# One kernel, one change: modulation products moved from TensorE to VectorE, and dependent attention steps spread by one more unit

## The chip, the cores and the metric

The kernel runs on one core of a Trainium2 chip. The metric is device time in microseconds (us) of one execution; three timed runs of the kernel before have a median of 2785.83 us (2782.52 to 2786.37). The profile is one further execution of 2782.78 us.

## The reference

Two transformer blocks, one after the other, on 256 tokens of width 2048, all in float32:

```
# first block (c is one vector of 2048, silu(c) scales and shifts everything)
mod = silu(c) @ w_ada + b_ada                     # 2048 x 12288
sh1, sc1, gt1, sh2, sc2, gt2 = split(mod, 6)
h = rms_norm(x, g_norm1) * (1 + sc1) + sh1
proj = h @ w_in                                    # q, k, v of 8 heads; cq, ckv, k_pe
a_out = subln(differential_attention(norm(q), norm(k), v, lam, rel_bias))
b_out = latent_attention(norm(cq) @ w_q_b, norm(ckv) @ w_kv_b, k_pe)
x = x + gt1 * (concat(a_out, b_out) @ w_out)
h2 = rms_norm(x, g_norm2) * (1 + sc2) + sh2
x = x + gt2 * ((silu(h2 @ w_gate) * (h2 @ w_up)) @ w_down)
# second block: one wide projection, a causal convolution, forgetting attention, gates,
# squared-relu feed-forward, a last norm
```

## The kernel before

Nothing is kept in bfloat16: every weight matrix is loaded as float32 and split into a high part (`w_hi`, made by ScalarE) and a low part (`w_lo`, VectorE subtracts the high part from the raw weights, line 1479). A **unit** is half a weight load: 12 matmuls of 128x512 on TensorE (line 529: high x high, low x high, high x low for two row chunks and two token tiles). All weights arrive by SyncE's queue in loads of 1 MB into four slots of `raw`; a load may start when the load four places before it has been used up. ScalarE and VectorE split three units ahead of TensorE (`AHEAD`).

Between the weight loads stand 96 loads of `w_ada` (numbered a, 0 to 95; the string `ORDER` says where). Four of them make one group of 512 columns of `mod`. Ten loads of `w_ada` come first, then two or three after each weight load, later one. Loads 0 to 31 are the groups of sh1 and sc1, which the first projection needs. A load of `w_ada` is used in one of two ways, chosen by `on_pe`:

- **on TensorE** (a below 80, before): `part_sums` multiplies the load with `silu(c)` in four matmuls into one PSUM bank (line 544; the profile shows eight rows a load), and VectorE then copies or adds the bank to the tile `part` (lines 1517 and 1519);
- **on VectorE** (a from 80 on): `part_products` multiplies the raw load by one column of `silu(c)` at a time, four instructions in a chain that adds up in `part` (line 1504 for the first of a group, line 1506 for the others).

When a group's four loads are in, `part_columns` lets TensorE sum `part` over its partitions (line 553) and VectorE adds the bias into `mcol` (lines 1533 and 1536). `modulation(u)` lists, for each unit u, which loads (`part`), sums (`columns`) and rows (`row`) come after it; TensorE, VectorE and ScalarE all follow that list in their own program order.

The first projection runs in 24 units (u = 0 to 23) over four quarters q of x's chunks. Each quarter waits for its part of x: VectorE's `mcol`, then ScalarE's scaling (line 1121), then VectorE's split into `actT_hi` and `actT_lo` (lines 1695 and 1696), in `modulated(q)`. Before that, x is turned and scaled by 1/rms on TensorE (`normT`, line 596).

All later work between units (norms of q and k, heads, transposes) is put down in `window(v)`, where v = u - 24. For each unit it lists steps, and every engine does its own share of a step after that unit: `qk` (squares, and VectorE's sums), `qkN` (VectorE, after GpSimd's 1/rms), `qkT` (TensorE's transposes, line 585), `lat0`, `lat0N`, `lat0T` the same for the latent part, and for each head h `da` (logits, bias and maximum), `daE` (exponentials on ScalarE), `daW` (weights on VectorE), `db` (transposes), `dc` (times v), `dcN` (norm) and `dd` (turned into the mixed activations). The head steps are placed by lags:

```python
for s, lag in (("dd", 8), ("dcN", 6), ("dc", 5), ("db", 4), ("daW", 2), ("da", 1), ("daE", 1)):
    if v >= lag and (v - lag) % 6 == 0 and (v - lag) // 6 < H:
        todo.append((s, (v - lag) // 6))
```

Every engine works through its instructions in program order: what stands behind a waiting instruction waits too.

Of the kernel before, what the change touches and what calls it, by code (L numbers as in the profile page):

```python
# [16 lines left out]
DC = D // P  # L17
# [6 lines left out]
H = 8  # L24
# [49 lines left out]
GT2 = 5 * D // NW  # L74


def on_pe(a):

    return a < 80


def modulation(u):

    def products(v):

        after = [0, 1] if v == 0 else [v // DU + 1]
        return [LOADS_A.index(k) for j in after if v % DU == 0 and 0 <= j < len(LOADS_W) - 1
                for k in range(LOADS_W[j] + 1, LOADS_W[j + 1])]  # L90
    events = [("row", a // 4) for a in products(u - 2) if a % 4 == 3 and ADA[a // 4] >= GT2] if u >= 2 else []
    if u >= 1:
        events += [("columns", a // 4) for a in products(u - 1)[-1:] if a % 4 == 3]
    for a in products(u):
        if a % 4 == 0 and a - 1 in products(u):
            events.append(("columns", a // 4 - 1))
        events.append(("part", a))
    return events
# [42 lines left out]
def build(nc, A, out, scr_bias, scr_x):  # L141
    ctx = ExitStack()
    with ctx:
# [170 lines left out]
        def window(v):  # L314


            todo = {-5: [("qk", 0)], -4: [("qkN", 0)], -3: [("qk", 2), ("qkT", 0)], -2: [("qkN", 2)],
                    -1: [("qkT", 2), ("v", 4)], 7: [("qk", 1)], 8: [("qkN", 1)], 10: [("qkT", 1)], 15: [("qk", 3)],
                    16: [("qkN", 3)], 18: [("qkT", 3)], 23: [("v", 5)]}.get(v, [])
            w = v - 24  # L320
            if w == 7:
                todo.append(("lat0",))
            if w == 8:
                todo.append(("lat0N",))
            if w == 10:
                todo.append(("lat0T",))
# [14 lines left out]

            for s, lag in (("dd", 8), ("dcN", 6), ("dc", 5), ("db", 4), ("daW", 2), ("da", 1), ("daE", 1)):
                if v >= lag and (v - lag) % 6 == 0 and (v - lag) // 6 < H:
                    todo.append((s, (v - lag) // 6))
            return todo
# [154 lines left out]
        def _(pe):  # L500
# [87 lines left out]

            def normT():

                pe.wait_ge(diag_ready, L.next("diag"))
                for k in range(0, DC, 2):
                    b, _ = wait_bank()
# [42 lines left out]

            def four_parts(n_):

                for r in range(4):
                    part_sums(4 * n_ + r)  # L640
                part_columns(n_)
            four_parts(0)
            pe.wait_ge(x_in, 16)
            normT()
            four_parts(1)
            cols_of(1, NROW2)

            pe.wait_ge(bias_in, 16)
            for n_ in range(6):
                b, _ = wait_bank()  # L650
                pe.matmul(bank[b][:, :], mirror, biasW[:, n_ * NW:(n_ + 1) * NW], start=True, stop=True) \
                    .then_inc(bank_full[b], 1)
            part_sums(8)
            part_sums(9)
            fills = {}
# [323 lines left out]
        def _(act):  # L979
# [131 lines left out]
            x_sums()  # L1111
            skip_banks(2 + 5)
            for k in range(0, DC, 2):
                bank_to(xT[:, k:k + 2, :].rearrange("p k s -> p (k s)"))
            skip_banks(5 + 1)

# [8 lines left out]
            for n_ in range(6):  # L1125
                bank_to(biasW[:, n_ * NW:(n_ + 1) * NW])
            skip_banks(2)
            act.wait_ge(lam_sum, 1)
# [335 lines left out]
        def _(dve):  # L1464
# [205 lines left out]

            def four_parts(n_):

                for r in range(4):
                    part_sums(4 * n_ + r)
                part_columns(n_)
            four_parts(0)
            diagonal(inv_rms())
            see_banks(8)
            four_parts(1)
            b = next_bank()  # L1680
# [19 lines left out]
            bias_fills = [(m % 2, m // 2 + 1) for m in (L.n["bank"] - 2, L.n["bank"] - 1)]  # L1700
            part_sums(8)
            part_sums(9)
            for _ in range(AHEAD):
# [515 lines left out]
```

## Time and profile before

| | before |
|---|---|
| timed runs, median (lowest to highest) | 2785.83 us (2782.52 to 2786.37) |
| profiled execution, its time / its span | 2782.78 us / 2781.0 us |
| TensorE busy | 2651.3 us, 95% |
| VectorE busy | 1611.0 us, 58% |
| ScalarE busy | 1160.0 us, 42% |
| DMA moved | 562.15 MB, 202 GB/s over the span |
| chain of waits that ended last | TensorE 83%, VectorE 8%, DMA 3%, ScalarE 2% |

The span is what the engines' records cover. The chain of waits follows the last instruction back to what released it, step by step. Matmul ends are modelled, so a busy TensorE is not always a TensorE at its peak; the granted clock, 1.00 for 2.4 GHz and 0.50 for 1.2 GHz, says how fast it could go in a stretch. The stretches used below begin at the first matmul of a unit: unit 18 at 165.7 us, unit 24 at 200.5, unit 52 at 335.1, unit 68 at 410.6.

### The profile page before, as it was taken

What the parts mean: (1) busy time and instruction counts of PE and PEld (TensorE: products, weight loads), DVE (VectorE), ACT (ScalarE), POOL (GpSimd) and SP (SyncE); (2) the same over time, 40 slices, a digit from 0 to 9 for tenths busy, and PEclk for the clock granted to TensorE, in tenths of its full rate; (3) what the DMA queues carried; (4) which work ended last, traced back from release to release, by engine and by line L of the source; (5) the groups of instructions that cost most, each with busy time, mean ns of one, the idle gap of its engine ahead of it and who ended that gap; (6) DMA issues with size and microseconds to landing.
All of it is one profiled execution on the core that took longest, in us unless ns stands there. A gap on an engine that the chain in (4) does not pass through costs nothing.

```text
span 2781.0 us, 33249 instructions
## 1 busy us (share of the span) xinstructions
PE 2651.3 (95%) x12222; PEld 2108.5 (76%) x12222; DVE 1611.0 (58%) x1781; ACT 1160.0 (42%) x1456; POOL 55.5 (2%) x84
## 2 busy tenths in 40 slices
PE   5899878989999999999999999999999999999997
PEld 2556665667888888888788877888788888888886
DVE  2455566566777555556855445456555655656565
ACT  2223343344433444444544445444444444444443
POOL 1010001000000000000000000000000000000000
PEclk9999988999999999999999999999999999999999
DMA  8886655656777655555465543566555565555553
GB/s 288 335 324 225 230 186 198 197 181 223 244 244 243 195 189 190 194 190 183 167 217 182 197 166 118 197 207 201 170 196 192 185 193 185 194 182 183 195 194 107
DMA packets 279248, 562.15 MB, mean 202 GB/s; under 512 B 9090, under 2 KB 13428, under 8 KB 278268
## 3 DMA queue, kind: packets, MB, share of 16 engines
q1 hardware_dynamic: 277072, 549.25, 58.9%
q0 software_dynamic: 1712, 9.64, 1.1%
q10 hardware_dynamic: 380, 2.13, 0.2%
q8 instruction: 54, 0.88, 0.1%
q14 instruction: 30, 0.25, 0.0%
HBM read 556.77 MB, written 4.21 MB: 202 GB/s over the span
## 4 chain that ended last, share of the span: by engine, by line
PE 83%; DVE 8%; DMA 3%; ACT 2%; issue 2%; POOL 1%; DVEq 0%; SPq 0%; POOLq 0%; ACTq 0%
PE acc L529 75%; DMA raw<-in_w_ada 2%; DVE w_lo L1479 2%; PE bank L544 2%; PE bank L585 2%; DVE part L1506 2%; DMA raw<-in_w_in 1%; PE bank L553 1%; POOL rstd L1411 1%; PE bank L596 1%; DVE part L1519 1%; ACT w_hi L998 1%; PE bank L733 1%; ACT probs L1195 0%; PE acc L724 0%
## 5 line engine op out<-in xcount | busy, mean ns | idle before, releaser
L1479 DVE TENSOR_TENSOR w_lo<-raw,w_hi 128x1024 fp32r<-128x1024 f32 x852 | 1037.7, 1225 | 830.3 <-ACT w_hi L998 797.6
L998 ACT ACTIVATE w_hi<-raw 128x1024 fp32r<-128x1024 f32 x852 | 900.9, 1060 | 1099.9 <-PE acc L529 967.3
L529 PE MATMUL acc<-w_hi,actT_hi 128*128 128x512 f32 (+1 forms) x2240 | 884.0, 395 | 6.2 <-DVE actT_lo L1585 3.1
L529 PE MATMUL acc<-w_lo,actT_hi 128*128 128x512 f32 (+1 forms) x2240 | 874.2, 390 | 0.0
L529 PE MATMUL acc<-w_hi,actT_lo 128*128 128x512 f32 (+1 forms) x2240 | 873.8, 390 | 0.0
L529 PEld LDWEIGHTS acc<-w_hi,actT_hi 128*128 128x128 f32 x2240 | 424.0, 189 | 125.6 <-issue 33.7
L529 PEld LDWEIGHTS acc<-w_hi,actT_lo 128*128 128x128 f32 x2240 | 423.5, 189 | 88.0
L529 PEld LDWEIGHTS acc<-w_lo,actT_hi 128*128 128x128 f32 x2240 | 423.9, 189 | 84.3
L529 PE MATMUL acc<-w_hi,mixT_hi 128*128 128x512 f32 (+1 forms) x1152 | 455.9, 396 | 5.4 <-DVE mixT_lo L1575 5.4
L529 PE MATMUL acc<-w_hi,mixT_lo 128*128 128x512 f32 (+1 forms) x1152 | 449.0, 390 | 0.0
L529 PE MATMUL acc<-w_lo,mixT_hi 128*128 128x512 f32 (+1 forms) x1152 | 448.6, 389 | 0.0
L529 PEld LDWEIGHTS acc<-w_hi,mixT_hi 128*128 128x128 f32 x1152 | 217.9, 189 | 65.1 <-issue 15.2
L529 PEld LDWEIGHTS acc<-w_hi,mixT_lo 128*128 128x128 f32 x1152 | 217.5, 189 | 44.7
L529 PEld LDWEIGHTS acc<-w_lo,mixT_hi 128*128 128x128 f32 x1152 | 217.9, 189 | 42.2
L544 PE MATMUL bank<-raw,ccol 128*32 128x512 f32 x640 | 96.7, 696 | 29.1 <-DMA raw<-in_w_ada 20.1
L1936 DVE TENSOR_TENSOR x_res<-x_res,acc 128x1024 f32<-128x1024 f32 x68 | 83.1, 1221 | 33.2 <-PE acc L529 33.2
L585 PE MATMUL bank<-cst,work 128*128 128x128 f32 x356 | 50.6, 281 | 19.4 <-DVEq L1522 8.3
L544 PEld LDWEIGHTS bank<-raw,ccol 128*32 128x32 f32 x640 | 14.8, 115 | 69.1 <-issue 41.2
L585 PEld LDWEIGHTS bank<-cst,work 128*128 128x128 f32 x356 | 42.3, 144 | 29.2 <-DVE work L1725 6.5
L1519 DVE TENSOR_TENSOR part<-part,bank 128x512 f32<-128x512 f32 x60 | 41.2, 686 | 40.1 <-PE bank L544 37.4
L553 PEld LDWEIGHTS bank<-ones,part 128*128 128x128 f32 x192 | 27.7, 220 | 33.0 <-DVE part L1519 26.8
L1936 DVE TENSOR_TENSOR wide<-wide,acc 128x1024 f32<-128x1024 f32 x36 | 44.0, 1221 | 14.5 <-PE acc L529 14.5
(245 smaller groups left out, 1121.3 us busy)
## 6 DMA issues: line engine op xcount, KB each, us to landing
raw<-in_w_ff SPq DMA_DIRECT2D x128, 1024.0 KB, 5.1
raw<-in_w_in SPq DMA_DIRECT2D x108, 1024.0 KB, 5.1
raw<-in_w_ada SPq DMA_DIRECT2D x96, 1024.0 KB, 6.0
raw<-in_w_gate SPq DMA_DIRECT2D x44, 1024.0 KB, 5.1
raw<-in_w_up SPq DMA_DIRECT2D x44, 1024.0 KB, 5.2
raw<-in_w_down SPq DMA_DIRECT2D x44, 1024.0 KB, 5.0
raw<-in_w_out SPq DMA_DIRECT2D x16, 1024.0 KB, 5.0
raw<-in_w_mix_out SPq DMA_DIRECT2D x16, 1024.0 KB, 5.0
```

Of the source, the lines that this page charges most:

```text
L529: last_mm = pe.matmul(acc[p][:, t, 0:width], act[x][:, k0 + c, t * P:(t + 1) * P], w[:, u % SPL, c * NW:c * NW + width], start=first and c ...
L544: ins = pe.matmul(bank[b][32 * c:32 * c + 32, :], ccol[:, 4 * (a % 4) + c, :], raw[:, ld % RAW, c * NW:(c + 1) * NW], start=True, stop=True)
L553: ins = pe.matmul(bank[b][:, j:j + 1], part[:, j * P:(j + 1) * P], ones[:, 0:1], start=True, stop=True)
L585: ins = pe.transpose(bank[b][:, j * P:(j + 1) * P], src_of(j), ident)
L596: ins = pe.matmul(bank[b][:, (2 * c + t) * P:(2 * c + t + 1) * P], x_res[:, t, (k + c) * P:(k + c + 1) * P], diag[:, t, :], start=True, st ...
L733: ins = pe.matmul(bank[b][:, 0:S], v[:, k, h * P:(h + 1) * P], attT[:, k, :], start=(k == 0), stop=(k == 1))
L998: act.activation(w_hi[:, u % SPL, :], raw[:, ld % RAW, (u % DU) * 1024:(u % DU + 1) * 1024], ACT.Copy) \
L1411: pool.tensor_tensor(slot, slot, half[:, 0:n], ALU.pow).then_inc(rstd_ready, 1)
L1479: dve.tensor_tensor(w_lo[:, u % SPL, :], raw[:, ld % RAW, (u % DU) * 1024:(u % DU + 1) * 1024], w_hi[:, u % SPL, :].bitcast(F32), ALU.subt ...
L1506: ins = dve.scalar_tensor_tensor(out=part[:, :], in0=src, scalar=ccol[:, k, 0:1], in1=part[:, :], op0=ALU.mult, op1=ALU.add)
L1519: ins = dve.tensor_tensor(part[:, :], part[:, :], bank[b][:, :], ALU.add)
L1936: link(dve.tensor_tensor(dst[:, :, g * NW:(g + 1) * NW], dst[:, :, g * NW:(g + 1) * NW], acc[g % 2][:, :, :], ALU.add))
```

## The change

Three edits, made in each engine's program alike:

1. `on_pe(a)` is true for a from 32 to 79 only. The 32 loads of sh1 and sc1 go through `part_products` on VectorE; their matmuls and bank additions are gone.
2. In the prologue, TensorE turns x in two halves (`normT(0, DC // 2)` and `normT(DC // 2, DC)`), between which loads of `w_ada` that stand on TensorE would be multiplied; VectorE makes the diagonal of 1/rms after the second load and not after the first group.
3. Steps of `window` are set further apart: `qkN` two units after `qk`, `qkT` one (before the first head) or two units after `qkN`, the same for `lat0`; for heads, `daE` one unit after `da`, `db` to `dcN` one unit later, `dd` two; heads 4 to 7 begin one unit earlier than the pattern of six. From u = 24 on, `columns` follows two units after the group's last load and not one, and `row` three and not two.

```diff
 def on_pe(a):
-    return a < 80
+    return 32 <= a < 80
...
-    events = [("row", a // 4) for a in products(u - 2) if a % 4 == 3 and ADA[a // 4] >= GT2] if u >= 2 else []
-    if u >= 1:
-        events += [("columns", a // 4) for a in products(u - 1)[-1:] if a % 4 == 3]
+    last = [a for v in (u - 1, u - 2) if v >= 0 and (v < 22) == (v == u - 1) for a in products(v)[-1:] if a % 4 == 3]
+    events = [("row", a // 4) for a in products(u - 3) if a % 4 == 3 and ADA[a // 4] >= GT2] if u >= 3 else []
+    events += [("columns", a // 4) for a in last]
...
-            todo = {-5: [("qk", 0)], -4: [("qkN", 0)], -3: [("qk", 2), ("qkT", 0)], -2: [("qkN", 2)],
-                    -1: [("qkT", 2), ("v", 4)], 7: [("qk", 1)], 8: [("qkN", 1)], 10: [("qkT", 1)], 15: [("qk", 3)],
-                    16: [("qkN", 3)], 18: [("qkT", 3)], 23: [("v", 5)]}.get(v, [])
+            todo = {-5: [("qk", 0)], -3: [("qkN", 0), ("qk", 2)], -2: [("qkT", 0)], -1: [("qkN", 2), ("v", 4)],
+                    0: [("qkT", 2)], 7: [("qk", 1)], 9: [("qkN", 1)], 11: [("qkT", 1)], 15: [("qk", 3)],
+                    17: [("qkN", 3)], 19: [("qkT", 3)], 23: [("v", 5)]}.get(v, [])
...
-            if w == 8:
+            if w == 9:
                 todo.append(("lat0N",))
-            if w == 10:
+            if w == 11:
                 todo.append(("lat0T",))
...
-            for s, lag in (("dd", 8), ("dcN", 6), ("dc", 5), ("db", 4), ("daW", 2), ("da", 1), ("daE", 1)):
-                if v >= lag and (v - lag) % 6 == 0 and (v - lag) // 6 < H:
-                    todo.append((s, (v - lag) // 6))
+            for s, lag in (("dd", 10), ("dcN", 7), ("dc", 6), ("db", 5), ("daW", 3), ("daE", 2), ("da", 1)):
+                for h in range(H):
+                    if v - lag == 6 * h - h // 4:
+                        todo.append((s, h))
```

The prologue on TensorE:

```diff
-            four_parts(0)
+            parts(0, 4)
+            part_columns(0)
             pe.wait_ge(x_in, 16)
-            normT()
-            four_parts(1)
+            normT(0, DC // 2)
+            parts(4, 6)
+            normT(DC // 2, DC)
+            parts(6, 8)
+            part_columns(1)
```

And on VectorE:

```diff
+            def parts(*a_):
+                for a in a_:
+                    (part_sums if on_pe(a) else part_products)(a)
-            four_parts(0)
-            diagonal(inv_rms())
-            see_banks(8)
-            four_parts(1)
+            dve.wait_ge(c_ready, 1)
+            parts(0, 1)
+            diagonal(inv_rms())
+            parts(2, 3)
+            part_columns(0)
+            L.n["bank"] += 4
+            parts(4, 5)
+            L.n["bank"] += 4
+            parts(6, 7)
+            part_columns(1)
```

How the change moves instructions on VectorE, at two places. The first is the start of the projection: the split of unit 3, then what follows units 0 and 1 (loads a = 10 to 13 and the sum of the group 8 to 11), up to the splits of the next two units. Before:

```order
L1479 TENSOR_TENSOR w_lo<-raw,w_hi 128x1024
L1519 TENSOR_TENSOR part<-part,bank 128x512 x2
L1533 TENSOR_TENSOR mcol<-bank,cols 128x4
L1517 COPY part<-bank 128x512
L1519 TENSOR_TENSOR part<-part,bank 128x512
L1479 TENSOR_TENSOR w_lo<-raw,w_hi 128x1024 x2
```

And with the change:

```order
L1491 TENSOR_TENSOR w_lo<-raw,w_hi 128x1024
L1518 SCALAR_TENSOR_TENSOR part<-raw,ccol,part 128x512 x8
L1545 TENSOR_TENSOR mcol<-bank,cols 128x4
L1516 TENSOR_SCALAR part<-raw,ccol 128x512
L1518 SCALAR_TENSOR_TENSOR part<-raw,ccol,part 128x512 x7
L1491 TENSOR_TENSOR w_lo<-raw,w_hi 128x1024 x2
```

Four short instructions on banks became sixteen on the raw loads, between the same splits.

The second is the first head, units 25 to 28: the bias and maximum of head 0 (lines 1814 and 1819 before), its weights (1824 to 1830), the last two bank additions of a group, and the group's sum (`mcol`). Before:

```order
L1814 SCALAR_TENSOR_TENSOR probs<-acc,wide 128x2x256 x2
L1819 TENSOR_REDUCE nmx<-probs 128x4
L1479 TENSOR_TENSOR w_lo<-raw,w_hi 128x1024
L1824 RECIPROCAL rr<-rs 128x4
L1825 TENSOR_SCALAR rr<-rr,lam 128x2
L1827 TENSOR_SCALAR probs<-probs,rr 128x256 x2
L1830 SCALAR_TENSOR_TENSOR att<-probs,rr 128x256 x2
L1519 TENSOR_TENSOR part<-part,bank 128x512 x2
L1479 TENSOR_TENSOR w_lo<-raw,w_hi 128x1024
L1533 TENSOR_TENSOR mcol<-bank,cols 128x4
```

And with the change:

```order
L1830 SCALAR_TENSOR_TENSOR probs<-acc,wide 128x2x256 x2
L1835 TENSOR_REDUCE nmx<-probs 128x4
L1491 TENSOR_TENSOR w_lo<-raw,w_hi 128x1024
L1531 TENSOR_TENSOR part<-part,bank 128x512 x2
L1491 TENSOR_TENSOR w_lo<-raw,w_hi 128x1024
L1840 RECIPROCAL rr<-rs 128x4
L1841 TENSOR_SCALAR rr<-rr,lam 128x2
L1843 TENSOR_SCALAR probs<-probs,rr 128x256 x2
L1846 SCALAR_TENSOR_TENSOR att<-probs,rr 128x256 x2
L1491 TENSOR_TENSOR w_lo<-raw,w_hi 128x1024
L1545 TENSOR_TENSOR mcol<-bank,cols 128x4
```

The weights of the head went behind the bank additions and behind one more split, and the group's sum behind a further one.

## Rows read from the trace of the kernel before

**Rows 1.** Busy time by stretch: span, TensorE, its weight loads, VectorE, ScalarE, GpSimd, clock, DMA.

```profile
15.50:155.00 139.50, 109.57 (x572) 62.86 (x573) 52.42 (x74) 38.74 (x51) 1.82 (x3) 0.94 0.88 322
165.70:200.50 34.80, 30.44 (x153) 19.23 (x152) 19.65 (x20) 10.81 (x13) 8.10 (x4) 0.90 0.84 308
200.50:335.10 134.60, 121.44 (x610) 83.79 (x609) 78.59 (x117) 51.04 (x101) 10.66 (x12) 0.94 0.68 237
335.10:410.60 75.50, 62.41 (x350) 46.96 (x350) 48.94 (x85) 29.59 (x69) 5.75 (x12) 0.86 0.61 195
```

**Rows 2.** TensorE in order of time, prologue: start, length, [idle before, releaser].

```profile
15.50 1.94 PE L544 MATMUL bank<-raw,ccol 128*32 128x512 f32 x8 [5.83 <-DMA raw<-in_w_ada]
23.29 1.93 PE L544 MATMUL bank<-raw,ccol 128*32 128x512 f32 x8 [5.85 <-DMA raw<-in_w_ada]
```

**Rows 3.** VectorE groups by shape: busy, mean ns | idle before.

```profile
L1506 DVE SCALAR_TENSOR_TENSOR part<-raw,ccol,part 128x512 f32<-128x512 f32 x60 | 45.1, 751 | 1.7
...
L1519 DVE TENSOR_TENSOR part<-part,bank 128x512 f32<-128x512 f32 x60 | 41.2, 686 | 40.1 <-PE bank L544 37.4
...
L1517 DVE COPY part<-bank 128x512 f32<-128x512 f32 x20 | 13.8, 690 | 39.4 <-PE bank L544 39.1
...
L1504 DVE TENSOR_SCALAR part<-raw,ccol 128x512 f32<-128x512 f32 x4 | 1.9, 482 | 0.0
```

**Rows 4.** VectorE in order of time, four products of one load and the next split.

```profile
680.27 3.11 DVE L1506 SCALAR_TENSOR_TENSOR part<-raw,ccol,part 128x512 f32<-128x512 f32 x4
683.50 2.36 DVE L1479 TENSOR_TENSOR w_lo<-raw,w_hi 128x1024 fp32r<-128x1024 f32 x2
```

**Rows 5.** VectorE in order of time, prologue and first projection.

```profile
69.80 1.23 DVE L1479 TENSOR_TENSOR w_lo<-raw,w_hi 128x1024 fp32r<-128x1024 f32 x1 [5.33 <-ACT w_hi L998]
...
94.52 0.69 DVE L1695 CAST actT_hi<-xT 128x1024 fp32r<-128x1024 f32 x1 [2.20 <-ACT xT L1121]
...
154.41 0.69 DVE L1519 TENSOR_TENSOR part<-part,bank 128x512 f32<-128x512 f32 x1 [0.17 <-PE bank L544]
```

**Rows 6.** Waits of VectorE from 15.5 to 155 us: total, times, longest.

```profile
DVE mcol L1533 <- PE bank L553: 8.2, 5, 2.0
DVE actT_hi L1695 <- ACT xT L1121: 5.4, 3, 2.2
```

**Rows 7.** TensorE in order of time: first matmuls of units 24 and 28, and what follows.

```profile
200.52 0.48 PE L529 MATMUL acc<-w_hi,actT_hi 128*128 128x512 f32 x1
...
203.44 1.92 PE L544 MATMUL bank<-raw,ccol 128*32 128x512 f32 x16
...
221.69 0.77 PE L529 MATMUL acc<-w_hi,actT_hi 128*128 128x512 f32 x1
...
226.55 0.60 PE L585 MATMUL bank<-cst,att 128*128 128x128 f32 x4
```

**Rows 8.** TensorE in order of time, waits where steps are moved.

```profile
219.97 1.87 PE L553 MATMUL bank<-ones,part 128*128 128x1 f32 x8 [2.76 <-DVE part L1519]
...
250.94 0.63 PE L585 MATMUL bank<-cst,work 128*128 128x128 f32 x4 [1.39 <-DVE mixT_lo L1575]
...
289.70 0.63 PE L585 MATMUL bank<-cst,work 128*128 128x128 f32 x4 [2.27 <-DVEq L1522]
...
334.23 1.05 PE L553 MATMUL bank<-ones,part 128*128 128x1 f32 x8 [2.83 <-DVE part L1519]
...
362.01 0.63 PE L585 MATMUL bank<-cst,work 128*128 128x128 f32 x4 [2.35 <-DVE mixT_lo L1575]
...
408.90 1.87 PE L553 MATMUL bank<-ones,part 128*128 128x1 f32 x8 [5.61 <-DVE part L1519]
```

**Rows 9.** VectorE in order of time, between unit 26 and unit 28.

```profile
215.33 1.23 DVE L1479 TENSOR_TENSOR w_lo<-raw,w_hi 128x1024 fp32r<-128x1024 f32 x1 [3.09 <-ACT w_hi L998]
...
218.40 1.51 DVE L1519 TENSOR_TENSOR part<-part,bank 128x512 f32<-128x512 f32 x2
```

**Rows 10.** Waits of TensorE from 480 to 840 us.

```profile
PE bank L553 <- DVE part L1506: 2.0, 3, 0.8
```

More of the change, by code:

```diff
@@ L587, in turn, with normT @@
                 return b, m
-            def normT():
-                pe.wait_ge(diag_ready, L.next("diag"))
-                for k in range(0, DC, 2):
+            def normT(first=0, last=DC):
+                if first == 0:
+                    pe.wait_ge(diag_ready, L.next("diag"))
+                for k in range(first, last, 2):
                     b, _ = wait_bank()
@@ L635, in _, with parts @@
             pe.wait_ge(const_set, 3)
[L637 to L641, printed above, removed]
-            four_parts(0)
-            pe.wait_ge(x_in, 16)
-            normT()
-            four_parts(1)
+            def parts(a0, a1):
+                for a in range(a0, a1):
+                    if on_pe(a):
+                        part_sums(a)
+            parts(0, 4)
+            part_columns(0)
+            pe.wait_ge(x_in, 16)
+            normT(0, DC // 2)
[3 more added lines that the diff above has]
+            part_columns(1)
             cols_of(1, NROW2)
@@ L652, in _ @@
                     .then_inc(bank_full[b], 1)
-            part_sums(8)
-            part_sums(9)
+            parts(8, 10)
             fills = {}
@@ L1111, in _, with skip_parts @@
             x_sums()
-            skip_banks(2 + 5)
+            def skip_parts(a0, a1):
+                skip_banks(sum(on_pe(a) for a in range(a0, a1)))
+            skip_banks(2 + 1)
+            skip_parts(0, 4)
             for k in range(0, DC, 2):
                 bank_to(xT[:, k:k + 2, :].rearrange("p k s -> p (k s)"))
-            skip_banks(5 + 1)
+                if k == DC // 2 - 2:
+                    skip_parts(4, 6)
+            skip_parts(6, 8)
+            skip_banks(1 + 1)
             def modulated(q):
@@ L1126, in _ @@
                 bank_to(biasW[:, n_ * NW:(n_ + 1) * NW])
-            skip_banks(2)
+            skip_parts(8, 10)
             act.wait_ge(lam_sum, 1)
@@ L1669, in _ @@
             dve.sem_inc(bank_free[b], 1)
[L1671 to L1675, printed above, removed]
-            four_parts(0)
-            diagonal(inv_rms())
-            see_banks(8)
-            four_parts(1)
+            def parts(*a_):
[3 more added lines that the diff above has]
+            parts(0, 1)
+            diagonal(inv_rms())
+            parts(2, 3)
[5 more added lines that the diff above has]
+            part_columns(1)
             b = next_bank()
@@ L1700, in _ @@
             bias_fills = [(m % 2, m // 2 + 1) for m in (L.n["bank"] - 2, L.n["bank"] - 1)]
-            part_sums(8)
-            part_sums(9)
+            parts(8, 9)
             for _ in range(AHEAD):
```

## The prediction, made before the change was run

> **What bounds the kernel now.** I read the profile in this order: the table of engines and the chain of waits (TensorE bounds the kernel as a whole), then busy time by stretch, to see where it does not, then the single waits of the stretches that the change touches. What lies behind unit 68 or so keeps its order, but for sums one unit later, so only four stretches matter.
>
> From 15.5 to 155 us (the prologue's products up to load 31) the loads decide: DMA is busy 88% of the time, while VectorE works 52.4 of 139.5 us [rows 1]. TensorE waits for loads from the first product on [rows 2]. Its own 109.6 us there are stretched by half-clock time and are not what ends last.
>
> From unit 18 to unit 24 (34.8 us), DMA is at 84% and TensorE at 87%. From unit 24 to 52 (134.6 us) and from 52 to 68 (75.5 us) DMA falls to 68% and 61%, and TensorE decides, in two ways [rows 1]. It idles, and after idling it runs at half clock: the granted clock is 0.94 and 0.86. A unit takes 2.9 us at full clock and 4.9 behind a wait (from its first matmul to what follows) [rows 7]. So what these stretches can give back is idle time plus (1 - clock) x stretch: 4.4 + 3.5 = 8 us for units 18 to 24, 13.2 + 8.1 = 21 for 24 to 52, 13.1 + 10.6 = 24 for 52 to 68.
>
> **The change, part by part.** *Products to VectorE.* Of such a load VectorE's chain of four takes 3.11 us, 3.23 with the gap to the next instruction [rows 4]; a group's first load has one 482 ns instruction for one of 751 [rows 3], so 2.96. Eight groups: 8 x (2.96 + 3 x 3.23) = 101 us come. Eight copies of 690 ns and 24 additions of 686 [rows 3] go: 22 us. VectorE's work up to load 31 becomes 52 + 101 - 22 = 131 us, and it does not come back to back. What stays idle:
> - load 1 lands at 23.3 us [rows 2]; load 0, there at 15.5, is done at 18.5: 5 us;
> - the second weight load lets VectorE go on at 69.8 us [rows 5], and it could have begun near 65.5: 4 us (two products and two splits behind the turn of x, which ends at about 57);
> - sums of a group: five cost 8.2 us now [rows 6]; in the seven that stand before load 31 there is nothing else in VectorE's queue, and TensorE meets them at half clock, so 2 us each: 14;
> - ScalarE's scaling of x between `mcol` and the split: 5.4 us, as now [rows 5, 6].
>
> That is 131 + 28 = 159 us; gaps between single instructions make it 161. It was 139.5, the last addition being at 154.4 [rows 5]: **+22 us**. VectorE takes the loads' place as the bound: 3.2 us a load of `w_ada`, where DMA, which moves 322 GB/s at 88% busy [rows 1], would need 2.9 if it were full; for a weight load VectorE has 2.4 us of splits [rows 4], and the waits above come on top. SyncE's queue keeps its order and waits for VectorE as now; four slots of about 3 us each are longer than a load takes to land, so loads stay ahead.
>
> What TensorE loses, 256 rows of line 544, is worth nothing here: it waits for VectorE instead of the loads. And it pays once more: units 16 and 17 stand behind the last sum of a group in its order, and the first runs at half clock, 2 us [rows 7]. **Unit 18 comes 24 us late**; bounds 17 (sums cost what they cost now, no gaps) and 32 (each sum and each turn of x 1 us more).
>
> *x in two halves.* No product of the prologue is left on TensorE, so nothing goes between the halves: 0. The diagonal now stands behind load 1 in VectorE's queue, some 27 us; the first group's sum, in front of the turns on TensorE, is about 2 us later than now. The second group's products hide that, and if they did not it is 2 us, within the bounds above.
>
> *Steps set apart.* VectorE's queue shows why TensorE waits: after unit 26 the split of a coming unit waits 3.1 us for ScalarE, which does the exponentials of head 0 first; behind it stand the head's weights, and only behind those, at 218.4, the two bank additions [rows 9] for which the group's sum on TensorE waits 2.8 us [rows 8]. With `daE` one unit later the split goes first; with `daW` one later the additions stand ahead of it; with `columns` one unit later there is a unit of 2.9 us [rows 7] besides. That wait should go. The same holds for the sum at 334.2 (2.8 us). The transposes of qk groups at 250.9 and 289.7 wait 1.4 and 2.3 us for VectorE's norm and its banks [rows 8], and get a unit more twice. After each of the four TensorE runs at half clock; together they and their half clock are most of the 21 us of units 24 to 52. I take **-16**; bounds -8 (only the two sums) and -21 (all).
>
> In units 52 to 68 the latent transposes (362.0, 2.4 us) get the same help. The sum at 408.9 waits 5.6 us [rows 8]; a unit more, there a narrow one, covers about half. VectorE is at 49 of 75.5 us there [rows 1], so its queue has less room. Half of 24: **-12**; bounds -4 and -18.
>
> In units 18 to 24 the first qk transposes get a unit more, but three loads in two units keep DMA near its limit: **-5** of 8; bounds -2 and -6.
>
> In the feed-forward part sums wait three times, 2.0 us together [rows 10]; a unit more removes it: **-2**; bounds 0 and -3. Rows of gates come a unit later and are used far behind: 0. GpSimd's queue takes the norms in the order of `window`; a norm's sums now come two units before its use, so GpSimd makes nobody wait.
>
> *The sum.* 24 - 5 - 16 - 12 - 2 = **-11 us**, against the profiled execution's own 2782.8: 2771.8. That execution lies 3 us below the median of the runs shown, so a median should lie near 2774.
>
> **A rule that speaks otherwise.** The 751 ns are the mean of 60 instructions of the same shape, on the same tiles [rows 3], and I take them. The Trainium skill, page "VectorE: DVE Perf Modes", section "The TRN2 errata", gives 58 cycles plus one per element at 0.96 GHz for an instruction from SBUF to SBUF, an estimate of 594 ns for 512 elements. By it a load would cost some 0.8 us less and the 32 loads 25 us, and the sum would be near -36. The trace disagrees, with its mean of 751.
>
> **The rivals.**
>
> *The prologue's loss stays, and VectorE's queue eats the rest (slower).* Place: units 31 to 43. With `qk` kept at v = 7 and heads kept at six units, unit 31 now holds three of VectorE's steps (sums of qk, norm of head 0, bias of head 1) and unit 33 two long ones (norm of qk, weights of head 1). If these run past the unit they stand in, transposes and sums wait again, each followed by half clock, and only half of the 35 us comes: 24 - 17 = +7, 2790 on this execution, 2793 for a median. It is slower by over 5.6 us as soon as less than 18 of the 35 come. For it: VectorE's idle time is waits for others, which spreading steps does not shorten. Against: it works 79 of 134.6 us from unit 24 to 52 [rows 1].
>
> *Half clock lasts.* TensorE now idles through most of the prologue. Now, one wait of 2.8 us is enough for a unit of 4.9 [rows 7, 8]. If it stays at half clock from unit 17 to 23, seven units at 2 us more are +14: 2786, 2789 for a median, no change. The Trainium skill, page "TensorE: Matmul & The Clock Gate", part "The HAM clock gate", says the same of idling: half rate is the default and activity releases it. Against: every unit behind such a wait is followed by one at full clock here.
>
> *Products are cheaper than their row.* If all four took what the first of a group takes, 482 ns [rows 3], VectorE's work would be 131 - 40 and the loads would decide again: prologue at +0, 2748, 2750 for a median. Against: 60 of 64 instructions take 751.
>
> *Loss and gain meet* in another way within 0.2%: the program's order does show 32 loads on VectorE, so the change does what it says, but a few us on either term are enough.
>
> **How the numbers follow.** A run of this kernel can tell 0.2%, 5.6 us, from no change. Forecast 0.52 and cheaper products 0.05: faster, 0.57. Half clock 0.13 and loss meeting gain 0.08: same, 0.21. VectorE's queue: slower, 0.22. The forecast's own range, by the bounds, is 2760 to 2785. With all best bounds it is 17 - 6 - 21 - 18 - 3 = -31, 2755 for a median; toward the slow side the range takes in the slower rival and its spread up to 2797. Predicted: 2774.
>
> **What would show it.** VectorE's products on `part` at 751 ns, VectorE busy over 125 us by load 31 and DMA clearly below 88% there; unit 18 near 190 us, unit 24 near 219, unit 52 near 338, unit 68 near 401; waits for `part` in the sums of units 27 and 51 gone, clock over 0.97 from unit 24 to 52. I am wrong on the prologue if unit 18 begins before 183 or after 198, and on the steps if units 24 to 52 take over 127 us.

## The result, and the profile after

| | before | after |
|---|---|---|
| four timed runs, median (lowest to highest) | 2784.74 us (2782.52 to 2786.37) | 2767.53 us (2766.33 to 2770.47) |
| ratio of the two, with its 95% interval | | 0.9939 (0.9925 to 0.9954) |
| span of the profiled execution | 2781.0 us | 2764.7 us |

The change makes the kernel 0.6% faster, 17 us. The page of the kernel after, its busy times and the shares of the chain that ended last:

```profile
PE 2615.8 (95%) x11966; PEld 2110.7 (76%) x11966; DVE 1682.3 (61%) x1877; ACT 1160.3 (42%) x1456; POOL 56.6 (2%) x84
...
PE 87%; DVE 9%; DMA 1%; ACT 1%; issue 1%; POOL 1%; DVEq 0%; SPq 0%; POOLq 0%; ACTq 0%
```

VectorE works 71 us more than before and TensorE 35.5 us less; in the chain DMA's share falls from 3% to 1%. But whole-run shares tell little here: a loss at the front is covered by gains behind it. This table shows where; it holds the first matmul of five units in the trace of each kernel, as the length in us of the stretch up to it (the first column from the span's start; "rest" from unit 80 to the span's end). The rows below the first two belong to the experiments.

| kernel | to unit 18 | 18 to 24 | 24 to 52 | 52 to 68 | 68 to 80 | rest | median of runs |
|---|---|---|---|---|---|---|---|
| before | 165.7 | 34.8 | 134.6 | 75.5 | 76.8 | 2293.6 | 2784.74 |
| after | 182.4 | 25.5 | 116.1 | 66.4 | 82.8 | 2291.6 | 2767.53 |
| e1 products only | 183.6 | 31.2 | 133.7 | 75.6 | 77.1 | 2293.5 | 2797.07 |
| e2 steps only | 167.4 | 28.7 | 116.7 | 66.7 | 83.0 | 2291.6 | 2751.72 |
| e3 steps, x in halves | 166.8 | 28.7 | 116.2 | 67.0 | 79.3 | 2290.2 | 2753.09 |
| e4 every second load | 167.8 | 27.6 | 116.6 | 66.4 | 82.9 | 2292.5 | 2755.08 |
| e9 three loads of four | 163.8 | 28.3 | 116.0 | 66.9 | 79.3 | 2290.1 | 2749.00 |
| e5 heads 4 to 7 late | 166.7 | 28.8 | 116.8 | 64.2 | 78.8 | 2295.0 | 2749.41 |
| e6 sums only | 170.5 | 33.7 | 133.4 | 68.8 | 86.9 | 2295.0 | 2780.72 |
| e7 heads only | 166.6 | 35.1 | 116.4 | 71.9 | 70.8 | 2294.0 | 2755.95 |
| e8 norms only | 165.8 | 29.5 | 129.1 | 72.4 | 77.2 | 2293.6 | 2769.50 |
| e10 heads and norms | 163.9 | 29.4 | 116.5 | 74.3 | 70.3 | 2294.0 | 2751.60 |
| e11 exponentials only | 165.2 | 34.8 | 117.0 | 67.5 | 70.6 | 2294.3 | 2750.26 |
| e12 exponentials, first norms | 165.3 | 28.4 | 118.8 | 66.8 | 68.2 | 2292.4 | 2745.46 |

After against before: +16.7 us up to unit 18, then -9.3, -18.5, -9.1, +6.0 and -2.0: -16.3 us together, as the spans say. One execution stands behind each row, and it need not be a middling one: that of e6 took 2790.15 us, 9 more than the median of its ten runs, those of e2 and e12 4 more and 4 less than theirs. The column to unit 18 shows how far chance reaches: the kernels with before's prologue (all but after, e1, e3, e4 and e9) lie from 163.9 to 170.5.

**The prologue.** The stretches of after, with the columns of [rows 1]: first load to last early product, then units 18 to 24, 24 to 52, 52 to 68, 68 to 80.

```profile
15.50:170.90 155.40, 88.26 (x325) 69.72 (x325) 123.23 (x169) 39.29 (x51) 2.69 (x3) 0.80 0.85 296
182.35:207.88 25.53, 24.92 (x137) 16.26 (x136) 16.05 (x17) 9.27 (x10) 8.14 (x4) 1.00 1.01 373
207.88:324.01 116.13, 114.33 (x616) 81.06 (x614) 80.65 (x119) 51.62 (x101) 9.80 (x12) 1.00 0.80 279
324.01:390.39 66.38, 57.10 (x352) 43.66 (x350) 44.05 (x74) 30.86 (x71) 5.71 (x12) 0.95 0.67 208
390.39:473.15 82.76, 64.75 (x293) 44.56 (x293) 55.21 (x107) 30.50 (x65) 13.85 (x17) 0.81 0.58 192
```

In the first line VectorE is busy 123 of 155 us where it was busy 52 of 140 [rows 1]. In the second and third TensorE's idle time is almost gone (0.6 of 25.5 and 1.8 of 116.1 us) and the clock is 1.00 where it was 0.90 and 0.94. Behind the prologue, the last line is the one place that became worse; the same stretch of the kernel before:

```profile
410.60:487.40 76.80, 62.97 (x285) 42.96 (x285) 49.72 (x96) 30.50 (x65) 12.88 (x17) 0.82 0.58 194
```

VectorE's waits of after from 15.5 to 170.9 us (total, times, longest), which answer to [rows 6]:

```profile
DVE mcol L1545 <- PE bank L554: 11.3, 7, 2.2
DVE actT_hi L1712 <- ACT xT L1133: 5.4, 3, 2.2
DVE part L1518 <- DMA raw<-in_w_ada: 5.0, 1, 5.0
DVE w_lo L1491 <- ACT w_hi L1003: 4.1, 2, 3.7
```

And its products by shape over the whole run (busy, mean ns | idle before), which answer to [rows 3]:

```profile
L1518 DVE SCALAR_TENSOR_TENSOR part<-raw,ccol,part 128x512 f32<-128x512 f32 x180 | 135.2, 751 | 10.9 <-DMA raw<-in_w_ada 5.0 <-DVE rt L1628 0.2
...
L1516 DVE TENSOR_SCALAR part<-raw,ccol 128x512 f32<-128x512 f32 x12 | 5.8, 483 | 5.7 <-DMA raw<-in_w_ada 4.7 <-DVE mcol L1545 1.0
```

From 15.5 us on VectorE waits for a load once, for load 1 (the 4.7 us of line 1516 are load 0, before that). TensorE waits for no load there at all, but for VectorE's products, at each group's sum; first the total from 15.5 to 171 us, then the last of these waits, in front of unit 16:

```profile
PE bank L554 <- DVE part L1518: 68.4, 8, 23.7
```

```profile
170.93 1.86 PE L554 MATMUL bank<-ones,part 128*128 128x1 f32 x8 [4.83 <-DVE part L1518]
```

The 180 products have the mean of the 60 before, 751 ns. VectorE in order of time shows what a group now is:

```profile
69.64 6.26 DVE L1518 SCALAR_TENSOR_TENSOR part<-raw,ccol,part 128x512 f32<-128x512 f32 x8
77.92 0.16 DVE L1545 TENSOR_TENSOR mcol<-bank,cols 128x4 f32<-128x4 f32 x1 [2.03 <-PE bank L554]
...
86.64 6.26 DVE L1518 SCALAR_TENSOR_TENSOR part<-raw,ccol,part 128x512 f32<-128x512 f32 x8
92.93 1.22 DVE L1491 TENSOR_TENSOR w_lo<-raw,w_hi 128x1024 fp32r<-128x1024 f32 x1
94.86 0.16 DVE L1545 TENSOR_TENSOR mcol<-bank,cols 128x4 f32<-128x4 f32 x1 [0.70 <-PE bank L554]
```

Eight products take 6.26 us, 3.13 a load, with no further gap where one load ends and the next begins. The group's sum waits 2.0 us where it stands right behind the products, and 0.7 where a split lies between.

**The first head.** VectorE after, the piece that answers to [rows 9]:

```profile
221.76 1.22 DVE L1491 TENSOR_TENSOR w_lo<-raw,w_hi 128x1024 fp32r<-128x1024 f32 x1
223.03 0.69 DVE L1531 TENSOR_TENSOR part<-part,bank 128x512 f32<-128x512 f32 x1
...
225.70 1.23 DVE L1491 TENSOR_TENSOR w_lo<-raw,w_hi 128x1024 fp32r<-128x1024 f32 x1 [1.13 <-ACT w_hi L1003]
226.84 0.17 DVE L1840 RECIPROCAL rr<-rs 128x4 f32<-128x4 f32 x1
```

The split behind the head's logits no longer waits (it waited 3.09 us), and the bank additions come right behind it. The sums of units 27 and 51, which waited 2.8 us each for `part` [rows 8], no longer wait for it; the first of them on TensorE:

```profile
229.37 0.95 PE L554 MATMUL bank<-ones,part 128*128 128x1 f32 x8
```

**What was given back.** Units 66 to 69 of after, first VectorE, then TensorE:

```profile
389.26 1.01 DVE L1782 TENSOR_TENSOR work<-acc,rstd 128x384 f32<-128x384 f32 x2
...
392.98 0.61 DVE L1861 SCALAR_TENSOR_TENSOR att<-att,rstd,gsub 128x128 f32<-128x128 f32 x2
393.74 1.29 DVE L1830 SCALAR_TENSOR_TENSOR probs<-acc,wide 128x512 f32<-128x512 f32 x2 [0.15 <-DVE att L1861]
395.18 1.22 DVE L1835 TENSOR_REDUCE nmx<-probs 128x4 f32<-128x1024 f32 x1
396.32 0.68 DVE L1531 TENSOR_TENSOR part<-part,bank 128x512 f32<-128x512 f32 x1
```

```profile
397.11 0.69 PE L586 MATMUL bank<-cst,att 128*128 128x128 f32 x2 [3.33 <-DVEq L1534]
400.08 1.84 PE L554 MATMUL bank<-ones,part 128*128 128x1 f32 x8 [2.29 <-ACT q_nope L1044]
```

Since heads 4 to 7 begin a unit earlier, the logits of the last head (lines 1830 and 1835) and the norm of the latent attention's first group of queries (line 1782 on) stand behind the same unit. VectorE works there from 389.3 to 397.0 us almost without a pause, TensorE waits 3.3 and 2.3 us, and the sum runs at half clock: 1.84 us, where the same eight rows take 1.02 at full clock in an earlier sum of this trace:

```profile
212.10 1.02 PE L554 MATMUL bank<-ones,part 128*128 128x1 f32 x8 [0.34 <-ACT x_res L1044]
```

Only the first of the two waits is new. The second, for ScalarE, stands in the kernel before as well:

```profile
417.33 0.66 PE L585 MATMUL bank<-cst,att 128*128 128x128 f32 x2 [2.27 <-ACT q_nope L1039]
```

### The profile page after: what moved, and what is told of

Same layout as the page of the kernel before. It is cut to its first block, busy times and chain, and to the rows that moved or that the text cites. A ratio compares the mean times of both kernels' runs of the same rounds, so it can differ in the third digit from the quotient of the medians.

```text
span 2764.7 us, 32798 instructions
## 1 busy us (share of the span) xinstructions
PE 2615.8 (95%) x11966; PEld 2110.7 (76%) x11966; DVE 1682.3 (61%) x1877; ACT 1160.3 (42%) x1456; POOL 56.6 (2%) x84
## 4 chain that ended last, share of the span: by engine, by line
PE 87%; DVE 9%; DMA 1%; ACT 1%; issue 1%; POOL 1%; DVEq 0%; SPq 0%; POOLq 0%; ACTq 0%
PE acc L530 79%; DVE part L1518 3%; PE bank L586 2%; DVE w_lo L1491 1%; PE bank L545 1%; DMA raw<-in_w_ada 1%; PE bank L554 1%; PE bank L738 1%; DMA raw<-in_w_in 0%; POOL rstd L1423 0%; PE acc L729 0%; PE acc L936 0%; PE acc L728 0%; ACT w_hi L1003 0%; PE acc L779 0%
## 5 line engine op out<-in xcount | busy, mean ns | idle before, releaser
L1518 DVE SCALAR_TENSOR_TENSOR part<-raw,ccol,part 128x512 f32<-128x512 f32 x180 | 135.2, 751 | 10.9 <-DMA raw<-in_w_ada 5.0
L554 PE MATMUL bank<-ones,part 128*128 128x1 f32 x192 | 31.8, 287 | 71.7 <-DVE part L1518 68.4
L554 PEld LDWEIGHTS bank<-ones,part 128*128 128x128 f32 x192 | 31.7, 245 | 79.3 <-DVE part L1518 47.7
L545 PE MATMUL bank<-raw,ccol 128*32 128x512 f32 x384 | 54.4, 650 | 7.6 <-DVE mixT_lo L1587 3.8
```

The lines of the kernel that those rows point to most:

```text
L545: ins = pe.matmul(bank[b][32 * c:32 * c + 32, :], ccol[:, 4 * (a % 4) + c, :], raw[:, ld % RAW, c * NW:(c + 1) * NW], start=True, stop=True)
L554: ins = pe.matmul(bank[b][:, j:j + 1], part[:, j * P:(j + 1) * P], ones[:, 0:1], start=True, stop=True)
L1518: ins = dve.scalar_tensor_tensor(out=part[:, :], in0=src, scalar=ccol[:, k, 0:1], in1=part[:, :], op0=ALU.mult, op1=ALU.add)
```

## The experiments

Twelve kernels, each timed against the kernel before. The first three split the change: products, steps, and x in halves.

**e1: products without steps.** The change, but its window of steps and its places of sums put back.

```diff
...
-            todo = {-5: [("qk", 0)], -3: [("qkN", 0), ("qk", 2)], -2: [("qkT", 0)], -1: [("qkN", 2), ("v", 4)],
...
+            todo = {-5: [("qk", 0)], -4: [("qkN", 0)], -3: [("qk", 2), ("qkT", 0)], -2: [("qkN", 2)],
...
-            for s, lag in (("dd", 10), ("dcN", 7), ("dc", 6), ("db", 5), ("daW", 3), ("daE", 2), ("da", 1)):
...
+            for s, lag in (("dd", 8), ("dcN", 6), ("dc", 5), ("db", 4), ("daW", 2), ("da", 1), ("daE", 1)):
...
```

> Only the products of loads 0 to 31 on VectorE (and the prologue's order that goes with it); all steps and sums where the kernel before has them. Theory (the two parts are separate, the first costs and the second pays): unit 18 begins at 182 us as in the changed kernel (165.7 before), units 24 to 68 take their old 210 us, and the kernel is slower than before by 8 to 17 us, near 2797. Rival (the products themselves pay, because TensorE loses 256 matmul passes): at or below before, 2785 or less.

Measured: 2797.07 us, ratio 1.0052 (1.0035 to 1.0068). The products alone make the kernel slower by 14 us. Unit 18 comes at 183.6; behind it units 18 to 24 are 3.6 us shorter than before, with no other edit in them.

**e2: steps without products.** The kernel before with the new window and the new places of sums.

> Only the steps and sums set apart; products and prologue as before. Theory: unit 18 begins at 166 us as before, units 24 to 68 take 182 us as in the changed kernel (210 before), and the kernel lies some 12 to 17 us below the changed one, 2750 to 2756. Rival (VectorE's queue at the products of the prologue was needed so that loads are ahead later): units 18 to 24 stay at 35 us and units 24 to 52 above 120, and the kernel is no better than 2765.

Measured: 2751.72 us, ratio 0.9883 (0.9866 to 0.9899). The steps alone give 32 us, and this kernel is faster than the change by 16. So the two halves of the change have opposite signs, and their sum, 14 - 32 = -18, is the measured -17.

**e3: the change with all early loads on TensorE again**, so that x's turns are in two halves with loads 4 and 5 between them.

```diff
-    return 32 <= a < 80
+    return a < 80
```

> As the one with the steps alone, but with x turned in two halves and the products of loads 4 to 7 on TensorE between and behind them. Theory: the loads stand still while TensorE turns x (DMA idles from about 42 to 48 us in the kernel before), so products between the halves free slots some 5 us earlier, and unit 18 begins 2 to 5 us earlier than with the steps alone. Rival (the second group is not what ends last): the same within 1.5 us.

Measured: 2753.09 us, ratio 0.9896 (0.9874 to 0.9918), unit 18 at 166.8 against e2's 167.4. The halves bring nothing that can be measured: the rival.

**e4 and e9: half, and three quarters, of the early loads on VectorE.**

```diff
-    return 32 <= a < 80
+    return a < 80 and (a >= 32 or a % 2 == 1)
```

> The changed kernel with every second load of the first 32 back on TensorE (odd numbers), the even ones on VectorE. Theory (the loss of the prologue is VectorE's 3.1 us for each of 32 loads, so 16 of them fit beside the loads): VectorE's products up to load 31 take 50 us and not 100, the loads decide again, unit 18 begins between 158 and 168 us, and the kernel comes to 2745 to 2754, below both. Rival (two engines in one chain wait for each other, product by product): unit 18 at 172 or later, 2758 or more.

Measured: 2755.08 us, ratio 0.9900 (0.9883 to 0.9917), a hair over the theory's upper end. Unit 18 at 167.8, as without any product on VectorE.

```diff
-    return 32 <= a < 80
+    return a < 80 and (a >= 32 or a % 4 == 3)
```

> The changed kernel, but every fourth of the 32 early loads (a = 3, 7, ... 31) goes through TensorE again; 24 stay on VectorE. It asks where VectorE takes the loads' place as the bound. In the changed kernel VectorE is busy 123 of 155.4 us up to the last early load and stands 32 us idle; with 16 of 32 loads it was busy 85 of 141.5 us and unit 18 came at 167.8, as with none. Theory (VectorE's chain sets the time once it is longer than the loads): eight loads less at 2.9 us busy, eight additions more at 0.7 make about 105 us busy; with idle time like that of the changed kernel (up to 32 us) this is 137 us or less, just under the loads' 141.5, so unit 18 at 167 to 172 and 2752 to 2759 us in all. Rival (each load on VectorE costs its share of the 16.7 us, so three quarters of it, some 12 us): unit 18 near 179, 2763 to 2768 us.

Measured: 2749.00 us, ratio 0.9876 (0.9860 to 0.9893), unit 18 at 163.8: earlier than the theory's 167 to 172, far from the rival's 179. The stretch from 15.5 to 157 us of e4, and then of e9, with the columns of [rows 1]:

```profile
15.50:157.00 141.50, 99.09 (x443) 63.70 (x444) 84.93 (x120) 38.70 (x51) 1.83 (x3) 0.84 0.88 315
```

```profile
15.50:157.00 141.50, 93.36 (x401) 66.61 (x402) 106.16 (x149) 39.10 (x52) 2.43 (x3) 0.86 0.90 324
```

VectorE takes some 33 and 54 us more work than before, and nothing is later; DMA stays at 88 and 90%. In both, TensorE waits for loads 36 us in all. The last eight loads, 17 us of work, are those that cost the 16.7 us. So the price is not so much per load: at 106 us of work VectorE's idle time still covers it, and the 17 us beyond cost about their own length. Where between 24 and 32 loads the bound changes was not tried. Moving covered work gains nothing that can be measured either: with 24 loads off TensorE the kernel takes 2749.00 us, with none (e2) 2751.72, less apart than their intervals are wide.

**e6, e7, e8: each kind of step alone**, on the kernel before: the sums one unit later, the heads' lags, the norms' places.

> Of the steps only the sums (and rows) later, from unit 24 on. Theory (a sum waits for a bank addition that VectorE makes late; one unit covers it): the waits at the sums of units 27, 51 and 67 shrink under 1 us, units 24 to 52 take 124 to 128 us (134.6 before), 52 to 68 some 70 to 73, total 12 to 18 us below before. Rival (VectorE is still as late, and the next step waits in the sum's place): units 24 to 52 above 130, total less than 6 us below before.

> Of the steps only the heads' lags (and heads 4 to 7 one unit earlier). Theory (the exponentials one unit later let ScalarE split the coming weights first, so VectorE's bank additions come early): the split behind unit 26 no longer waits 3.1 us, sums wait under 1 us although they stand where they did, units 24 to 52 take 124 to 128 us, total 8 to 14 us below before. Rival (the norms and their transposes are what holds the heads back): units 24 to 52 above 130.

> Of the steps only the norms and transposes of q, k and the latent part. Theory: units 18 to 24 shorten from 35 to 29 to 32 us, the waits of the transposes at units 35, 43 and 59 shrink, units 24 to 52 take 126 to 130 us, total 8 to 15 us below before. Rival (the norms are late because the heads in front of them in VectorE's queue are): units 24 to 52 stay above 131.

Measured: sums 2780.72 us, ratio 0.9992 (0.9983 to 1.0002), nothing; heads 2755.95, ratio 0.9902 (0.9886 to 0.9919), -27.5 us; norms 2769.50, ratio 0.9949 (0.9933 to 0.9964), -14 us. The theory on the sums fell, and the heads gave twice what it gave them; the norms' total lies within theirs. The trace of e6 says why. VectorE, then TensorE, at a head's logits:

```profile
303.25 1.22 DVE L1819 TENSOR_REDUCE nmx<-probs 128x4 f32<-128x1024 f32 x1
307.56 1.23 DVE L1479 TENSOR_TENSOR w_lo<-raw,w_hi 128x1024 fp32r<-128x1024 f32 x1 [3.09 <-ACT w_hi L998]
308.70 0.42 DVE L1575 TENSOR_TENSOR mixT_lo<-bank,mixT_hi 128x256 fp32r<-128x256 f32 x1
```

```profile
309.26 1.47 PE L544 MATMUL bank<-raw,ccol 128*32 128x512 f32 x8 [3.55 <-DVE mixT_lo L1575]
```

The sum that stood behind the late split has moved on, but the split still waits 3.09 us for ScalarE, which does the exponentials first; now a bank that TensorE needs is what comes late. The wait has changed its name: from unit 24 to 52 TensorE's 5.6 us of waits at two sums are gone, and it idles 12.4 us all the same, where it idled 13.2, at a clock of 0.94 as before. With the heads alone the same piece of VectorE's queue reads:

```profile
212.21 1.22 DVE L1820 TENSOR_REDUCE nmx<-probs 128x4 f32<-128x1024 f32 x1
213.35 1.22 DVE L1480 TENSOR_TENSOR w_lo<-raw,w_hi 128x1024 fp32r<-128x1024 f32 x1
214.61 0.69 DVE L1520 TENSOR_TENSOR part<-part,bank 128x512 f32<-128x512 f32 x1
```

The wait is gone, and with it, though the sums are where they were, TensorE's. The norms work elsewhere. VectorE of the kernel before, in units 18 to 24:

```profile
183.91 1.22 DVE L1719 TENSOR_TENSOR work<-acc,rstd 128x1024 f32<-128x1024 f32 x1 [2.80 <-POOL rstd L1411]
...
194.73 1.23 DVE L1719 TENSOR_TENSOR work<-acc,rstd 128x1024 f32<-128x1024 f32 x1 [2.79 <-POOL rstd L1411]
```

Twice VectorE stands 2.8 us for GpSimd's 1/rms, whose sums came only one unit before; with the norms alone both follow their splits without a wait, and units 18 to 24 are 5.3 us shorter. The first of them in e8:

```profile
184.96 1.22 DVE L1719 TENSOR_TENSOR work<-acc,rstd 128x1024 f32<-128x1024 f32 x1
```

**e5: heads 4 to 7 back on the pattern of six** (e2 with one expression changed). It asks whether the collision behind unit 66 is what was given back. VectorE takes GpSimd's results in order, so in this kernel the norm of head 7 and the first norm of the latent keys and values exchange their 1/rms, and what it computes is not the reference; the amount of work is the same.

```diff
-                    if v - lag == 6 * h - h // 4:
+                    if v - lag == 6 * h:
```

> The steps alone, but heads 4 to 7 one unit later (six units apart throughout), so that the bias of head 7 no longer follows the same unit as the norm of the first q_b pair. Theory (units 68 to 80 gave 6 us back because these two stand one behind the other in VectorE's queue, and the bank addition and TensorE's transposes behind them): units 68 to 80 take 75 to 79 us and not 83, and the kernel lies 3 to 7 us below the steps alone. Rival (TensorE only reaches VectorE's own chain of q_b norms sooner): units 68 to 80 stay at 81 to 84 us, total within 2 us.

Measured: 2749.41 us, ratio 0.9877 (0.9861 to 0.9894). Units 52 to 80 take 143.0 us instead of e2's 149.7, as its theory said for the part behind unit 68 (78.8 us), but the rest of this execution is 3.4 us longer, and the medians differ by 2 us, less than their intervals. The collision costs time in its place; that it costs the kernel more than 2 us is not shown.

**e10: heads and norms, sums where they were.**

> The kernel before with the new places of heads and norms, but the sums where they were (one unit after a group's last load, not two). The three parts alone gave -27.5 (heads), -14 (norms) and -3 (sums), 44 together, where all three in one kernel gave 32; the sums alone made units 68 to 80 10 us longer and units 52 to 68 7 us shorter. Theory (the sums add nothing that heads and norms have not given already, and move a collision to units 68 to 80): 2742 to 2750 us, units 18 to 24 near 29 us, 24 to 52 near 117, 52 to 80 near 143 (as with the heads alone) and not 150. Rival (heads and norms overlap in what they give, the sums are needed for the rest): 2752 to 2758 us, with units 52 to 80 at 148 or more.

Measured: 2751.60 us, ratio 0.9883 (0.9866 to 0.9899): the time of e2, 1.6 us above the theory's range, although the stretches are the theory's (116.5 us, and 144.6 from unit 52 to 80). TensorE shows the exchange: the sum behind unit 66, left in its old place, now waits for the crowded VectorE itself.

```profile
382.41 1.86 PE L554 MATMUL bank<-ones,part 128*128 128x1 f32 x8 [8.44 <-DVE part L1520]
```

The sums' extra unit takes away this wait and puts those of units 67 to 69 in its place. In all it is worth nothing. e6 shows the same exchange: with the sums alone units 52 to 68 are 6.7 us shorter than before and units 68 to 80 10.2 longer.

**e11: the exponentials alone.** One line of the kernel before: `daE` one unit after `da`, `daW` behind it, everything else as it was.

```diff
-            for s, lag in (("dd", 8), ("dcN", 6), ("dc", 5), ("db", 4), ("daW", 2), ("da", 1), ("daE", 1)):
+            for s, lag in (("dd", 8), ("dcN", 6), ("dc", 5), ("db", 4), ("daW", 3), ("daE", 2), ("da", 1)):
```

> The kernel before with one piece of the head lags alone: the exponentials (daE) one unit after the logits and not in the same unit, the weights (daW) three units after and not two; db, dc, dcN, dd, the pattern of six units, norms and sums as before. In the trace with the sums alone VectorE still waits 3.09 us for ScalarE's high part behind a head's logits, and what stands behind that wait is late in turn; in the trace with all heads' lags that wait is gone. Theory (ScalarE's exponentials in front of the high part of a coming unit are the cause, and their one unit is what the gain of the heads is made of): units 24 to 52 in 117 to 122 us, clock 0.98 or more, 2758 to 2766 us in all. Rival (the transposes, products with v and norms need their unit more as well): units 24 to 52 at 125 us or more, 2770 to 2781 us.

Measured: 2750.26 us, ratio 0.9884 (0.9866 to 0.9901). This one line gives what all of the steps together give. Units 24 to 52 and 52 to 68 of its trace:

```profile
199.94:316.97 117.03, 114.01 (x611) 79.84 (x610) 77.39 (x112) 51.09 (x101) 9.76 (x12) 1.00 0.78 274
316.97:384.46 67.49, 57.21 (x351) 44.10 (x350) 50.11 (x90) 31.13 (x71) 5.64 (x12) 0.94 0.66 215
```

Clock 1.00 and 117.0 us: the theory's stretch. At the first head the split no longer waits, and neither does the group's sum, left where it was:

```profile
211.60 1.22 DVE L1479 TENSOR_TENSOR w_lo<-raw,w_hi 128x1024 fp32r<-128x1024 f32 x1
```

```profile
216.49 0.95 PE L553 MATMUL bank<-ones,part 128*128 128x1 f32 x8
```

TensorE's waits at the transposes of the qk groups (250.9 and 289.7 in [rows 8]) are gone from unit 24 to 52 as well, though no norm has moved: of 13.2 us that TensorE idled there, 3.0 are left. The line moves the weights (`daW`) together with the exponentials; that they could bring this without the exponentials is not tested, but the 3.09 us that are gone stood in front of the weights. The total is better than the theory expected, because units 52 to 80 gain as well, 14.2 us, and nothing is given back behind unit 68 (70.6 us; before 76.8, with all steps 83.0).

**e12: the exponentials and the first two norms**, the two pieces that had shown a gain of their own in different stretches.

> The exponentials one unit later, as in the run before, and of the norms only the first two (before the first head: norm two units after its sums, transposes one after that); nothing else of the change. Theory (the two pieces lie in different stretches, so they add): units 18 to 24 in 28.5 to 30 us instead of 34.8, units 24 to 52 stay at 117, 2742 to 2747 us in all. Rival (units 18 to 24 are set by the loads, and what the norms give there is taken back by the next stretch): units 24 to 52 at 121 us or more and 2749 to 2753 us.

Measured: 2745.46 us, ratio 0.9870 (0.9853 to 0.9886). The pieces add, as the theory said: units 18 to 24 in 28.4 us, units 24 to 52 in 118.8. By its median it is the fastest of all the kernels here, 22 us faster than the change, with two places changed and no product moved; its lead on e9 and e5, under 4 us, is within the intervals.

## Why the prediction was right in sign, and where its steps were off

*Unit 18, +24 predicted: +16.7.* The mechanism was right: the last load's products end at 170.9 us (the last addition before ended at 155.1), VectorE is the bound, the loads wait for it. The 28 us that VectorE was to stand idle are the 25.8 of the four waits shown and 1.7 of shorter ones. Mis-sized was the work with its gaps, 131 + 2 us: it is 128, 123.2 of work and 4.7 of gaps. The step that failed is "3.23 with the gap to the next instruction": the 3.11 us of [rows 4] already held the gaps within a chain, and the next load's products follow with no more, 3.13 a load, so 3 us of gaps were counted that are not there, and the sum's last 2 us counted them once more. With 751 ns alone the rows give 8 x (0.48 + 3 x 0.75) + 24 x 4 x 0.75 = 94 us for the products, and 52 + 94 - 22 = 124 us of work. Units 16 and 17, which were to add 2 us, added 0.9. By its own marks the step was just wrong: unit 18 began at 182.4 where 183 was the limit (e1: 183.6), and VectorE was busy 123 us and not over 125.

*x in two halves, 0:* e3 shows no effect.

*Units 18 to 24, -5 predicted with -6 as the bound: -9.3.* Two causes, of which the prediction had half of one. The norms give 5.3 (e8), by GpSimd's 1/rms, on which VectorE waited; the prediction had looked at TensorE's transposes only. Another 3.6 come with the slow prologue itself (e1): there TensorE waits 1.1 us for loads where it waited 2.2 (0.2 in the kernel after), and the clock is 1.00 and not 0.90. So some fifth of the prologue's loss was paid back in the next stretch. "DMA near its limit" was no limit: it moved 373 GB/s there, and 308 before [rows 1].

*Units 24 to 52, -16 predicted: -18.5.* Right in size, and wrong in why. The prediction gave the gain to each of the three kinds of step for the waits that it saw on TensorE. Its own reading of [rows 9] named the true cause first, ScalarE's exponentials in front of a high part; e6 and e11 show that it decides: moving the sums away from it brings 1.2 us, where the prediction's bound for the sums alone was 8, and moving the exponentials brings 17.6. The norms alone bring 5.5 here (e8), but nothing on top of the heads (e7 116.4, e10 116.5).

*Units 52 to 68, -12 predicted: -9.1; units 68 to 80, 0 predicted: +6.0.* Here the term was too good, and the second stretch was not thought of at all. The mechanism is that of the slower rival, long steps of VectorE behind one unit, at another place: not units 31 to 43, where the clock is now 1.00, but units 66 to 69. That the loss behind unit 68 comes from the change's other steps is shown by e11, which has none of them (70.6). It comes with the sums, which alone make this stretch 86.9 us (e6) and without which it is 70.3 (e10), and with the earlier heads (e5 78.8, e2 83.0).

*Feed-forward sums, -2:* the waits of [rows 10] are gone, and the rest is 2.0 us shorter; but e6 has the same sums and a rest of 2295.0, so the size is not settled.

*The sum*, -11 predicted and -16.3 measured on the profiled executions, errs by 5: the prologue's 7 and the norms' 4 too pessimistic, units 24 to 52 2.5 too pessimistic as well, units 52 to 80 9 too optimistic. That errors of 14 one way and 9 the other leave only 5 is luck; that the sign came out is not, since the steps' gain exceeds the prologue's loss in e1 and e2 alone.

*The rivals.* Half clock did not last: from unit 18 to 24 the clock is 1.00. VectorE's queue did crowd, but behind unit 66, and took 6.0 us back, not half of the 35. Products were not cheaper: 751 ns again, over three times as many instructions. That rival's price was off: 120 of the 128 products at 482 for 751 ns are 32 us less and not 40. The estimate of 594 ns by the Trainium skill, page "VectorE: DVE Perf Modes", section "The TRN2 errata", is not borne out; the section itself says that this row under-predicts single operations. By that estimate, 594 for 751 ns, a load would have cost 0.6 us less and the 32 loads some 19, not 25, and the sum would have been near -30.

## What to carry to other kernels

When a wait is found, follow it back to the first instruction that was late, and move that: here one unit for ScalarE's exponentials was worth as much as all the moves of the change together, and moving the sums that stood behind the wait only gave the wait another name. An engine that is idle 60% of a stretch can take work at no cost, but only up to the point where its chain with its own waits is as long as the bound beside it; look for that point by moving a half and three quarters before moving all, and ask first what the engine that is relieved would do with the time. And a change of several parts whose sum is a small gain is worth taking apart: here one part cost 14 us and another gave 32.

## What the runs showed that was not expected

- A load's four products follow the last load's without a gap: eight in 6.26 us, while the same eight at their mean of 751 ns are 6.0.
- DMA moved 373 GB/s for 25 us in units 18 to 24 of after, at a share of 1.01; the prologue, which seemed bound by it, had 322 at 0.88 [rows 1].
- The parts' gains don't add: 27.5 + 14 + 3 = 44 us alone, 32 together. From unit 24 to 52 the heads alone (116.4 us) leave the norms nothing to gain, and from 52 to 80 all steps together take 149.7 us where the heads alone take 142.7.
- The same prologue put unit 18 anywhere from 163.9 to 170.5 us in nine executions of nine kernels, so a single trace says little about differences of a few us there.
